# Recurrence levels of a two-layer trunk in 32-column strips, with their reads, two scalings and eight weight splits on other engines

## The edit

**Levels.** Each of a level's eight 128 by 128 products is cut into four: a strip of 32 columns of `k_lev` (32 of the 128 key positions, which come out on 32 PSUM partitions) by the 32 columns of `q_lev` that the level needs, its own strip for levels 0 to 4 and 7, the neighbouring strip for level 5, and for level 6 the 64 columns of the other half. A level is now 32 matmuls in place of 8, and for v below 7 all of it lies in one bank.

**Reads.** Levels 0 to 4 go by `copy_predicated` into a narrow matrix `hnear` (8 by 32 columns, in place of 8 by 128). Levels 5 and 6 are no longer read on DVE: ACT's new `levels_far` copies `hnear` into the diagonal blocks of `hatt`, then the neighbouring blocks of level 5 from PSUM (eight copies in all), and two copies for level 6. Level 7 stays as it was, with the mask `diagonal`. The masks now come in five DMAs on POOL's queue.

**Scalings.** The eight scalings of `attention_out` go to ACT (after the split that follows panel 11), the inverse stays on DVE. The four operations of each `forget` go to ACT behind the sigmoid.

**Low halves.** `POOL_UNITS` is empty, so DVE makes the low halves of these eight units too.

```diff
-POOL_UNITS = [2 * c + 4 for c in range(STEP["win", 10], STEP["win", 15] + 2)]
+POOL_UNITS = ()
...
-                    pool.dma_start(level_mask, levels).then_inc(s_level, 16)
+                    pool.dma_start(diagonal, levels[:, NLEV, :]).then_inc(s_level, 16)
+                    for s in range(P // STRIP):
+                        rows = slice(s * STRIP, (s + 1) * STRIP)
+                        pool.dma_start(near_mask[rows], levels[rows, 0:5, rows]).then_inc(s_level, 16)
...
+            def attention_out(l):
+
+                act.wait_ge(pt0_read, l + 1)
+                act.wait_ge(pv_done, l + 1)
+                for u in range(8):
+                    hc = slice((u % 4) * HD, (u % 4 + 1) * HD)
+                    ins = A(br[:, 1, u // 4, hc], ps[:, 4 + u // 4, hc], ACT.Copy, scale=pinv[:, u:u + 1])
+                ins.then_inc(br_ready, 1)
+
+            def levels_far(l, v):
+
+                if v == 5:
+                    act.wait_ge(lev_read, 8 * l + 5)
+                    for s in range(P // STRIP):
+                        rows = slice(s * STRIP, (s + 1) * STRIP)
+                        A(hatt[rows, :, rows], hnear[rows], ACT.Copy)
+                act.wait_ge(lev_done, 8 * l + v + 1)
+                for s in range(P // STRIP if v == 5 else 2):
+                    width = STRIP if v == 5 else 2 * STRIP
+                    rows, cols = (slice(b * width, (b + 1) * width) for b in (s, s ^ 1))
+                    ins = A(hatt[rows, :, cols], ps[rows, 6, 0:8 * width].rearrange("p (u t) -> p u t", u=8), ACT.Copy)
+                ins.then_inc(lev_read, 1)
...
                     mix_split(l, 2 * c + 3)
+                    if j == 16:
+                        levels_far(l, 6)
                     panel(l, j)
...
+                    if j == 11:
+                        attention_out(l)
+                    if j == 15:
+                        levels_far(l, 5)
...
-                        A(dst, ps[:, 6:8, :], ACT.Sigmoid).then_inc(t_read_act, 1)
+                        A(dst, ps[:, 6:8, :], ACT.Sigmoid).then_inc(sig_done, 1)
+                        act.wait_ge(sig_done, 2 * l + q - 4)
+                        for h in range(H):
+                            part, c = dst[:, :, h * HD:(h + 1) * HD], 4 * (q - 5) + h
+                            ins = A(part, part, ACT.Identity, scale=olb[:, l, c:c + 1], bias=lb[:, l, c:c + 1])
+                        ins.then_inc(t_read_act, 1)
...
+                width = 2 * STRIP if v == 6 else STRIP
                 for u in range(8):
-                    ins = mm(ps[:, 6 + u // 4, (u % 4) * P:(u % 4 + 1) * P], k_lev[:, u * P:(u + 1) * P],
-                             q[:, u * P:(u + 1) * P], start=True, stop=True)
+                    for s in range(P // STRIP):
+                        rows = slice(s * STRIP, (s + 1) * STRIP)
+                        first = {5: (s ^ 1) * STRIP, 6: (1 - s // 2) * 2 * STRIP}.get(v, s * STRIP)
+                        if v == NLEV:
+                            out = ps[rows, 6 + u // 4, (u % 4) * P + first:(u % 4) * P + first + width]
+                        else:
+                            out = ps[rows, 6, u * width:(u + 1) * width]
+                        ins = mm(out, k_lev[:, u * P + s * STRIP:u * P + (s + 1) * STRIP],
+                                 q[:, u * P + first:u * P + first + width], start=True, stop=True, skip_group_check=True)
                 ins.then_inc(lev_done, 1)
...
-                V.copy_predicated(hatt.rearrange("p (u t) -> p u t", u=8),
-                                  level_mask[:, v, :].unsqueeze(1).broadcast_to([P, 8, P]),
-                                  ps[:, 6:8, :].rearrange("p b (h t) -> p (b h) t", h=H)).then_inc(lev_read, 1)
...
+                    V.copy_predicated(hnear, near_mask[:, v, :].unsqueeze(1).broadcast_to([P, 8, STRIP]),
+                                      ps[:, 6, 0:8 * STRIP].rearrange("p (u t) -> p u t", u=8)).then_inc(lev_read, 1)
...
                 ahead(l, "win", 11)
-                attention_out(l)
                 level_read(l, 0)
...
                 ahead(l, "win", 15)
-                level_read(l, 5)
                 products(l, 6)
                 ahead(l, "br", 1)
                 gated(l, 1)
-                level_read(l, 6)
```

More of the change, by code:

```diff
@@ L48 @@
 NLEV = 7
+STRIP = 32
 PIECES = 2 * KD + 3
@@ L190, in program @@
         b_prex, q_lev, k_lev = (u2[:, i * D:(i + 1) * D] for i in range(3))
-        hatt = u2[:, 4 * D:5 * D]
+        hatt = u2[:, 4 * D:5 * D].rearrange("p (u t) -> p u t", u=8)
+        hnear = u2[:, 3 * D:3 * D + 8 * STRIP].rearrange("p (u t) -> p u t", u=8)
         act_s = u[:, 0:2 * W].rearrange("p (t c) -> p t c", t=2)[:, :, 0:FS]
@@ L208, in program @@
         cv = cache[:, W:2 * W]
-        level_mask = sb("level_mask", 8 * P, I32).rearrange("p (v t) -> p v t", v=8)
+        near_mask = sb("near_mask", 5 * STRIP, I32).rearrange("p (v t) -> p v t", v=5)
+        diagonal = sb("diagonal", P, I32)
         con = sb("con", NCONST)
@@ L318, in program @@
         t_read_act = sem("turned_read_act")
+        sig_done = sem("forget_sigmoid_done")
         ratt_done = sem("ratt_done")
@@ L1702, in recurrence_out @@
                         u = 4 * g + h
-                        ins = mm(ps[:, 6 + g, hc], hatt[:, u * P:(u + 1) * P], rv_hi[:, g, hc], start=True, stop=(g == 0))
+                        ins = mm(ps[:, 6 + g, hc], hatt[:, u, :], rv_hi[:, g, hc], start=True, stop=(g == 0))
                         if g:
@@ L1930, in logits0, with sums_inverse @@
                 V.tensor_scalar(negmax[:, 0:4], negmax[:, 0:4], -1.0, None, ALU.mult).then_inc(max0_ready, 1)
-            def attention_out(l):
+            def sums_inverse(l):
                 dve.wait_ge(p1_ready, l + 1)
                 dve.wait_ge(p0_ready, l + 1)
[L1935 to L1940, removed]
+                V.reciprocal(pinv, psums)
             def forget(l, d, f, k):
                 dve.wait_ge(t_read_act, 2 * l + d + 1)
[L1945 to L1949, removed]
                 link(V.tensor_scalar(f, f, F_MIN, None, ALU.max))
@@ L1983, in level_read @@
                 dve.wait_ge(lev_done, 8 * l + v + 1)
-                dve.wait_ge(s_level, 16)
-                V.copy_predicated(hatt.rearrange("p (u t) -> p u t", u=8),
-                                  level_mask[:, v, :].unsqueeze(1).broadcast_to([P, 8, P]),
-                                  ps[:, 6:8, :].rearrange("p b (h t) -> p (b h) t", h=H)).then_inc(lev_read, 1)
+                dve.wait_ge(s_level, 16 * 5)
+                if v == NLEV:
+                    V.copy_predicated(hatt, diagonal.unsqueeze(1).broadcast_to([P, 8, P]),
+                                      ps[:, 6:8, :].rearrange("p b (h t) -> p (b h) t", h=H)).then_inc(lev_read, 1)
+                else:
+                    V.copy_predicated(hnear, near_mask[:, v, :].unsqueeze(1).broadcast_to([P, 8, STRIP]),
+                                      ps[:, 6, 0:8 * STRIP].rearrange("p (u t) -> p u t", u=8)).then_inc(lev_read, 1)
             def heads_turned(l, n, bank):
@@ L2331, in _ @@
                 ahead(l, "win", 10)
+                sums_inverse(l)
                 dve.wait_ge(pt0_done, l + 1)
```

## What the kernel has to compute

```python
f = lb + (1.0 - lb) * jax.nn.sigmoid(z)           # forget gate, log taken later
a = jnp.cumsum(gi, axis=2)
pair = jnp.exp(jnp.where(causal, a[..n..] - a[..m..], 0.0)) * causal_f
att = jnp.einsum('bhnd,bhmd,bhnmd->bhnm', qi, ki, pair)
o = jnp.einsum('bhnm,bhme->bhne', att, vi) + jnp.einsum('bhnd,bhde->bhne', qi * jnp.exp(a), s)
...
proj = jnp.einsum('nbtw,nwd->btnd', br, P['w_br'][l])
gates = jax.nn.sigmoid(mg.reshape(B, T, N_BRANCH, D_MODEL))
out = jnp.sum(gates * proj, axis=2) @ P['w_o'][l]
```

## The kernel as it stood

| | |
|---|---|
| runs | 1733.62, 1733.97, 1732.45 us (median 1733.62) |
| the profiled execution | 1733.03 us, of which 1731.2 us are the span on the engines |
| instructions | 20353 |
| busy share of the span | PE 96%, DVE 73%, ACT 57%, POOL 7% |
| mean granted clock of PE | 0.984 |
| HBM | 271 GB/s |
| layer 0, panels 8 to 17 with the levels | about 188 to 311 us |
| layer 1, the same | about 731 to 854 us |

### Profiler output for the unedited kernel

One profiled execution on the slowest core, in us unless ns is written; L12 is line 12 of the kernel. 1 busy time (PEld: TensorE's weight loads), 2 busy tenths in 40 slices (PEclk: granted clock), 3 DMA queues, 4 the chain that ended last, 5 costly groups with the idle time before them and its releaser, 6 DMA issues.

```text
span 1731.2 us, 20353 instructions
## 1 busy us (share of the span) xinstructions
PE 1658.4 (96%) x8166; PEld 1350.6 (78%) x8166; DVE 1263.9 (73%) x1118; ACT 987.4 (57%) x1008; POOL 124.6 (7%) x85
## 2 busy tenths in 40 slices
PE   5999999989999899999887999999999999999997
PEld 2778888777778677888776888888888888888886
DVE  3655898654445645598754888888888888888986
ACT  4534533553334633543344777777777777777775
POOL 1100233000000110043100000000000000000000
PEclk9999999999999999999996999999999999999999
DMA  9874444477772576444424999999999999999992
GB/s 398 328 298 178 146 154 169 176 274 268 293 283 89 216 291 231 174 165 148 158 105 164 348 365 360 351 358 348 359 351 368 340 362 361 346 361 358 371 374 87
DMA packets 56255, 470.61 MB, mean 272 GB/s; under 512 B 6400, under 2 KB 6448, under 8 KB 9056
## 3 DMA queue, kind: packets, MB, share of 16 engines
q1 hardware_dynamic: 53712, 461.27, 71.9%
q0 software_dynamic: 2448, 8.01, 1.2%
HBM read 465.05 MB, written 4.19 MB: 271 GB/s over the span
## 4 chain that ended last, share of the span: by engine, by line
PE 89%; ACT 4%; DVE 3%; DMA 3%; issue 2%; POOL 0%; POOLq 0%; DVEq 0%; SPq 0%; ACTq 0%
PE ps L1149 25%; PE ps L1151 25%; PE ps L1150 25%; PE ps L1118 2%; PE ps L1252 2%; PE ps L1350 1%; DMA ring<-in_w_in 1%; PE ps L1474 1%; ACT w_hi L846 1%; PE ps L1509 1%; PE ps L1225 1%; DVE ring_lo L2102 1%; PE ps L1167 1%; PE ps L1170 1%; DMA ring<-in_w_mod 0%
## 5 line engine op out<-in xcount | busy, mean ns | idle before, releaser
L2102 DVE TENSOR_TENSOR ring_lo<-ring,w_hi 128x2048 fp32r<-128x2048 f32 x296 | 677.8, 2292 | 143.5 <-ACT w_hi L846 142.7
L846 ACT ACTIVATE w_hi<-ring 128x2048 fp32r<-128x2048 f32 x296 | 566.2, 1915 | 85.0 <-PE ps L1151 79.8
L1149 PE MATMUL ps<-ring_lo,h_both 128*128 128x512 f32 x1120 | 445.2, 398 | 7.2 <-issue 6.4
L827 ACT ACTIVATE ring_lo<-ring 128x2048 fp32r<-128x2048 f32 x90 | 172.3, 1915 | 195.5 <-PE ps L1151 185.5
L2016 DVE TENSOR_TENSOR ring_lo<-ring,ring_lo 128x2048 fp32r<-128x2048 f32 x74 | 177.8, 2407 | 117.2 <-ACT ring_lo L827 116.5
L1149 PEld LDWEIGHTS ps<-ring_lo,h_both 128*128 128x128 f32 x1120 | 210.3, 188 | 59.1 <-issue 16.3
L1151 PE MATMUL ps<-ring_lo,h_both 128*128 128x512 f32 x592 | 230.8, 390 | 0.0
L1150 PE MATMUL ps<-ring_lo,h_both 128*128 128x512 f32 x592 | 230.5, 389 | 0.0
L1151 PE MATMUL ps<-w_hi,h_both 128*128 128x512 f32 x528 | 206.1, 390 | 0.0
L1150 PE MATMUL ps<-w_hi,h_both 128*128 128x512 f32 x528 | 205.8, 390 | 0.0
L1149 PE MATMUL ps<-ring_lo,act_hi 128*128 128x512 f32 x440 | 174.5, 396 | 0.8 <-issue 0.3
(11 more groups left out here) (319 smaller groups left out, 1919.6 us busy)
## 6 DMA issues: line engine op xcount, KB each, us to landing
ring<-in_w_ff SPq DMA_DIRECT2D x297, 1024.0 KB, 5.0
ring<-in_w_in SPq DMA_DIRECT2D x36, 2048.0 KB, 8.6
u<-in_w_mod SPq DMA_DIRECT2D x21, 2048.0 KB, 9.0
ring<-in_w_br SPq DMA_DIRECT2D x6, 2048.0 KB, 7.7
ring<-in_w_o SPq DMA_DIRECT2D x4, 2048.0 KB, 7.7
ring<-in_w_mod SPq DMA_DIRECT2D x3, 2048.0 KB, 16.7
out<-state_out POOLq DMA_DIRECT2D x4, 512.0 KB, 5.6
x_sb<-in_x SPq DMA_DIRECT2D x1, 1024.0 KB, 10.5
```

The costliest lines, as they stand in the source:

```text
L827: A(hi, ring[s][:, half * UNIT:(half + 1) * UNIT], ACT.Copy).then_inc(mix_hi, 1)
L846: A(part_hi(p, n), ring[slab_slot(n)][:, p * UNIT:(p + 1) * UNIT], ACT.Copy).then_inc(hi_ready[p], 1)
L1149: mm(out, a_hi, b_lo, start=start, stop=False, skip_group_check=True)
L2102: V.tensor_tensor(ring_lo[slot][:, part], ring[slot][:, part], part_hi(p, n).bitcast(F32), ALU.subtract)\
```

## Measured

| | before | after |
|---|---|---|
| median of the runs, us | 1733.06 (1732.45 to 1733.97, 5 runs) | **1742.18** (1740.26 to 1743.02, 5 runs) |
| profiled execution, us | 1733.03 | 1740.93 |
| span, us | 1731.2 | 1739.1 |
| busy PE, DVE, ACT, POOL, us | 1658.4, 1263.9, 987.4, 124.6 | 1648.0, 1231.0, 1008.5, 49.8 |

A forecast was written before the change was run, and what follows sets the result against it. PE was taken to bound the kernel (89% of the chain that ended last). 1733.0 - 11.8 (levels) + 4.3 (unit 32) + 5.2 (level 5's copies) + 9.4 (clock) = 1740.1 profiled, 1741 us as median, range 1730 to 1758.

The forecast's parts named there:

- two waits: PE's waits at panels 14 and 16 in each layer grow from 1.6 us each to 4.7 and some 5 us.
- signs of being wrong: Clock at 1.00 behind the waits, a level over 1.5 us, or PE waiting at another place than these two.
- The price of a level: A level of 64 records takes 0.8 us in place of 1.78 (bounds 0.6 and 2.1); level 6 takes 1.2.
- rival of strips in turn: Strips run one by one or each set waits for weights: a level costs 2.1 us, total 1757 to 1761; chance 0.20.
- The gain of the levels: Six levels in each of two layers at 0.8 us in place of 1.78: -11.8 us (-14.2 to +3.8).
- the other six a layer are on PE's path: Levels other than 3 and 6, which end in waits, save PE their full shortening: 12 x (1.78 - 0.8) us.
- Unit 32 in front of `gated`: Panel 14: DVE's low half precedes `gated`, 5.45 us from ACT's start to PE's in place of 3.30; +2.15 a layer.
- Level 5's copies: Panel 16: unit 38's split, eight ACT copies and level 6 take 6.2 us, not 3.28; +2.6 a layer (2.2 to 2.9).
- The clock: Half clock behind the longer waits at panels 14 and 16, four times 2.35 us: +9.4 us (6.5 to 12.2).
- rival of a holding clock: Clock stays full at panels 14 and 16: sum loses 9.4, giving 1731.3 us, or 1728.9 with cheaper levels; chance 0.14.
- What lies beside other work: Moved scalings, `forget`, DVE's load and relief, POOL's DMAs and shorter reads, taken as hidden or covered: costed at nothing.

The follow-up runs named there:

- experiment 3: The kernel with both orders: changed kernel with `gated`'s first half ahead of DVE's low halves and level 5's copies ahead of ACT's high halves; 1713.59 us, ratio 0.9883.
- experiment 9: Changed kernel with `gated`'s first half and level 5's copies both moved ahead, and the eight low halves a layer back on POOL; 1713.63 us, ratio 0.9892.
- experiment 1: Changed kernel with DVE's order alone edited: first half of `gated` ahead of both low halves there, second half between them; 1728.5 us, ratio 0.9975.
- experiment 4: Changed kernel with the eight low halves a layer back on POOL; 1734.6 us, ratio 1.001.
- Experiment 2: The copies' edit: changed kernel with level 5's copies on ACT ahead of the high halves of units 37 and 38; 1741.07 us, ratio 1.0046.
- Experiment 5: Changed kernel with thrown-away matmuls in PE's two waits a layer, 20 behind level 3 and 22 ahead of level 6; 1731.92 us, ratio 0.9997.
- Experiment 6: Changed kernel with the scalings of `attention_out` and the four operations of each `forget` back on DVE; 1742.46 us, ratio 1.0048.

## Afterwards

### Why the prediction was right

The forecast was 1741 in a range of 1730 to 1758, slower with 0.77; measured were 1742.18. Its two waits came where it put them, for the reasons that it gave, and with the half clock behind them. One of its own signs of being wrong came, too, in a small way: PE waits at two more places in each layer, 0.64 us in front of projections 0 and 1. The steps, each held against the trace:

- **The price of a level** (0.8 us): in the kernel with both orders 240.11 + 0.23 to 241.15 is 0.81 us, and level 6 is 1.12 (1.2 forecast). The rival of strips in turn is out: 64 records, the end of the last included, take 0.76 us, which is under 12 ns apiece (under 24 for each of the 32 matmuls). The Trainium skill's floor of about 25 ns between matmul starts ("TensorE: Matmul & The Clock Gate", section "Wait — 56ns, not 53.3ns?"), by which a level would cost 1.9 us as an estimate, doesn't hold here for f32 matmuls on four strips of columns.
- **The gain of the levels** (-11.8): this term was mis-sized. Levels 0, 1, 4 and 7 gave 0.78 to 0.93 us each, since before they cost PE about 1.7 and not 1.78 (level 7: 298.08 to 299.78). Levels 2 and 5 gave 0.21: projections 0 and 1 also wait for ACT's read of panels 13 and 15, 1.08 us, which a level of 1.7 had hidden and one of 0.8 doesn't (experiment 9). The step that failed is "the other six a layer are on PE's path". Sum of the six levels in both layers, each from the matmul ahead of it to the one behind: -8.0.
- **Unit 32 in front of `gated`** (+2.15 a layer, 5.45 us from ACT's start to panel 14): 5.47 us, and +2.17 between the projection's end and the panel. Experiments 1 and 4 take it away in two ways.
- **Level 5's copies** (+2.6 a layer, between 2.2 and 2.9): the delay of panel 16 grew from 3.54 to 7.30, +3.76. Of this 0.84 is level 6 at half clock (289.85 to 291.72, 1.87, in place of 1.03 in experiment 3); the rest, 2.9, is the upper bound. So 0.84 of the 3.76 is a price of the clock, which the forecast had not put into this term. The copies took 3.22 us, so the bound from the rows of 0.385 was right, and the value between was not. Experiment 2 showed `gated` right behind them, +2.2, as the lower bound said.
- **The clock** (+9.4): 6.6 behind the waits, at the forecast's lower end (6.5), since the half clock covered 2.95 to 3.80 busy us at each place where the mean of the earlier trace rows had 4.7; and 1.7 in level 6, 8.3 in all. Experiment 5 gives 7.7 in the two stretches. The rival of a holding clock is out: all four places fell to 0.50.
- **What lies beside other work**: nothing. Experiment 6 for the scalings, experiment 9 for the relief and load of DVE.

The sum by the trace is -8.0 + 4.3 + 7.5 + 6.6 = +10.4 us; the two stretches grew by 10.1. To the profiled 7.9 some 2.2 us are missing, which lie elsewhere in the kernel, where half-clock spells moved: 369.2 to 376.0 and 874.4 to 877.7 were at 0.50 before and not after, and after has one at 574.6 instead:

```profile
574.60:578.00 3.40, 3.40 (x17) 3.21 (x16) 2.73 (x7) 3.08 (x7) 0.00 (x0) 0.50 0.00 0
```

By half the busy time these are 3.0 us less after (an estimate); why they moved, no run shows. That the forecast hit its number is in part luck: the levels' gain was 3.8 us too high, panel 16's term 2.3 too low (1.7 of it level 6's half clock), and the clock behind the waits 2.8 too high. That makes 3.3 us more than forecast; the 2.2 elsewhere and the 0.3 between the sum and the stretches bring it to 0.8, the 1740.93 of the profiled execution against 1740.1.

### What to carry to other kernels

When work moves to another engine, ask what stands ahead of it in that engine's program and what that waits for; here a low half of 2.29 us cost nothing as load (experiments 3 and 9) and 2.2 us a layer, with a half clock behind it, by its place ahead of the work that PE waited for. A wait removed may show only the next one, so look at what would end last then (the copies' edit gave 1.1 us alone and 14.9 once `gated` was early as well). And where PE is shortened, look at what the longer step had hidden behind it: a level of 0.8 us no longer covers a read of 1.08.

### What the hardware showed that was not expected

Copies on ACT did not get cheaper with a fourth of the partitions: eight copies of 32 partitions by 256 took 1.68 us and 1.54 us per four, 0.42 and 0.39 each, beside 0.385 for 128 partitions by 256. After a PE wait of 2.2 us, the clock held in one layer and fell in the other (experiment 4), in the same kernel and execution. And filling two waits a layer with thrown-away matmuls was worth 10.3 us of 1742, of which 7.7 lie in the two stretches, where the clock stayed at 1.00.
